# A value copy moved ahead of two shift sums, and three more warm-up multiplies, in a hybrid decoder layer

## What was changed

`y_evac(0)` goes ahead of `shift_sum(0)`, and `shift_sum(1)` goes behind `lo(slot(M_V12))`. In the opening `warm` also runs for the last block of x (k = 7), and for k = 3 it issues three multiplies in place of one.

```diff
@@ -1029,14 +1029,14 @@
             normalise(2)
             normalise(3)
             lo(slot(M_K12))
+            y_evac(0)
             shift_sum(0)
-            shift_sum(1)
-            y_evac(0)
             dve.wait_ge(slot_used, slot(M_K0) + 1)
             for f in range(2):
                 dve.tensor_scalar(k0[:, f, :], banks[K0_BANKS[f]][:, 0:NEAR], 0.125, None, ALU.mult).then_inc(kv_evac, 1)
             lo(slot(M_K12B))
             lo(slot(M_V12))
+            shift_sum(1)
             shift_sum(2)
             shift_sum(3)
             lo(slot(M_V12B))
@@ -1195,11 +1195,10 @@
             for j in range(2):
                 last = pe.matmul(banks[4 + j][:, :], ones[0:1, :], c_first[:, j * T:(j + 1) * T], start=True, stop=True)
             last.then_inc(c_spread, 1)
-            for k in range(KC - 1):
+            for k in range(KC):
                 pe.wait_ge(x_landed[k // 2], 16)
                 pe.wait_ge(sq_ready, k + 1)
-                warm(k, 1)
-            pe.wait_ge(x_landed[KC // 2 - 1], 16)
+                warm(k, 3 if k == 3 else 1)
             pe.wait_ge(sq_used, KC - 1)
             for b in range(TB):
                 last = pe.matmul(banks[7][:, b:b + 1], tmpB[:, 0, b * P:(b + 1) * P], ones[:, 0:1], start=True, stop=True)
```

## The computation

```python
h = modulate(rms_norm(x, norm_ffn1), sh1, sc1)
x = x + 0.5 * gt1 * swiglu(h, ffn1_w_gate, ffn1_w_up, ffn1_w_down)
h = modulate(rms_norm(x, norm_mix), sh2, sc2)
x = x + gt2 * hybrid_mixer(h, ...)          # dilated attention (A) and fox attention (B)
h = modulate(rms_norm(x, norm_ffn2), sh3, sc3)
x = x + 0.5 * gt3 * swiglu(h, ffn2_w_gate, ffn2_w_up, ffn2_w_down)
return rms_norm(x, norm_final)
# in the mixer
y_b = forgetting_attention(q_b, k_b, v_b, f_logit) @ w_branch_b
merged = sigmoid(ga) * y_a + sigmoid(gb) * y_b
```

## The kernel as it stood

| | before |
|---|---|
| time, median of 3 runs | 591.32 us (589.65 to 673.94) |
| profiled execution, its own time | 591.5 us |
| its span (slowest core, 4) | 589.6 us |
| spans of the 8 cores | 584.4 to 589.6 us |
| granted clock of the cores | 0.994 to 0.999 |
| PE busy | 575.8 us (98%) |
| PEld busy | 450.2 us (76%) |
| DVE busy | 309.6 us (53%) |
| ACT busy | 173.8 us (29%) |
| chain that ended last | PE 94%, DMA 2%, DVE 2%, ACT 1% |

### One profiled run, no edit

The page is one execution under the profiler, slowest core; times in us unless marked ns, Lnnn a source line. Parts: engine busy times, 40 slices in busy tenths (PEclk is TensorE's granted clock), DMA queues, the critical chain, the costliest instruction groups (busy, mean ns, idle before and its releaser), DMA issues.

```text
span 589.6 us, 7372 instructions; the slowest of 8 cores (584.4 to 589.6 us)
## 1 busy us (share of the span) xinstructions
PE 575.8 (98%) x3090; PEld 450.2 (76%) x3090; DVE 309.6 (53%) x462; ACT 173.8 (29%) x225; POOL 63.2 (11%) x91
## 2 busy tenths in 40 slices
PE   6899999999999999999999999999999999999996
PEld 3688888888888888888888889995786887743464
DVE  3699477655656556566352415465325758541003
ACT  4444542232232232222122123135024233321011
POOL 0000011110111111111100000002990000000000
PEclk9999999999999999999999999999999999999999
DMA  7999266755745746745643227387999779899993
GB/s 210 333 310 341 103 184 213 262 197 188 278 177 200 274 168 229 267 160 228 240 137 132 98 99 248 166 273 230 326 343 302 297 274 329 318 332 346 345 347 127
DMA packets 26914, 141.97 MB, mean 241 GB/s; under 512 B 3153, under 2 KB 3537, under 8 KB 16770
## 3 DMA queue, kind: packets, MB, share of 16 engines
q1 hardware_dynamic: 18818, 112.14, 55.7%
q0 software_dynamic: 8064, 29.36, 13.7%
HBM read 141.23 MB, written 0.26 MB: 240 GB/s over the span
## 4 chain that ended last, share of the span: by engine, by line
PE 94%; DMA 2%; DVE 2%; ACT 1%; SPq 0%; issue 0%; DVEq 0%; ACTq 0%
PE bank L1162 22%; PE bank L1164 22%; PE bank L1163 22%; PE bank L1310 10%; PE bank L1324 5%; PE bank L1245 2%; PE bank L1244 2%; PE bank L1239 2%; DMA xT<-in_xt 2%; PE bank L1498 1%; PE bank L1418 1%; PE bank L1347 1%; PE bank L1386 1%; DVE tmpA L751 1%; PE bank L1397 0%; PE bank L1180 0%
## 5 line engine op out<-in xcount | busy, mean ns | idle before, releaser
L1162 PE MATMUL bank<-h,whi_lo 128*128 128x512 f32 (+2 forms) x336 | 127.1, 378 | 0.1
L1163 PE MATMUL bank<-h,whi_lo 128*128 128x512 f32 (+2 forms) x336 | 126.5, 376 | 0.0
L1164 PE MATMUL bank<-h,raw_lo 128*128 128x512 f32 x288 | 112.0, 389 | 0.0
L718 DVE TENSOR_TENSOR raw_lo<-raw,whi_lo 128x2048 fp32r<-128x2048 f32 (+1 forms) x32 | 71.2, 2224 | 75.8 <-ACT whi_lo L484 75.8
L763 DVE SCALAR_TENSOR_TENSOR ada_ring<-ada_ring,c_row 128x1024 f32<-128x1024 f32 x56 | 67.6, 1222 | 55.3 <-DMA ada_ring<-in_ada_t 55.3
L484 ACT ACTIVATE whi_lo<-raw 128x2048 fp32r<-128x2048 f32 (+1 forms) x32 | 59.6, 1862 | 116.5 <-DMA raw<-in_w_stream 111.0
L1162 PE MATMUL bank<-hid,whi_lo 128*128 128x512 f32 (+1 forms) x220 | 76.4, 347 | 0.0
L1163 PE MATMUL bank<-hid,whi_lo 128*128 128x512 f32 (+1 forms) x220 | 76.2, 347 | 0.0
L1164 PE MATMUL bank<-hid,raw_lo 128*128 128x512 f32 (+1 forms) x220 | 76.2, 347 | 0.0
L1162 PEld LDWEIGHTS bank<-h,whi_lo 128*128 128x128 f32 x336 | 63.2, 188 | 12.4 <-issue 1.0
L1163 PEld LDWEIGHTS bank<-h,whi_lo 128*128 128x128 f32 x336 | 63.2, 188 | 11.3
(11 more groups left out here) (299 smaller groups left out, 749.4 us busy)
## 6 DMA issues: line engine op xcount, KB each, us to landing
raw<-in_w_stream SPq DMA_DIRECT2D x41, 1024.0 KB, 7.2
ada_ring<-in_ada_t POOLq DMA_DIRECT2D x56, 512.0 KB, 5.1
rawz<-in_w_stream SPq DMA_DIRECT2D x8, 1024.0 KB, 10.0
rawy<-in_w_stream SPq DMA_DIRECT2D x8, 1024.0 KB, 10.6
ada_pro<-in_ada_t SPq DMA_DIRECT2D x7, 1024.0 KB, 9.9
rawx<-in_w_stream SPq DMA_DIRECT2D x7, 1024.0 KB, 9.4
lead<-in_w_stream SPq DMA_DIRECT2D x8, 512.0 KB, 11.1
rawh<-in_w_stream SPq DMA_DIRECT2D x4, 1024.0 KB, 13.9
```

What stands on the lines that cost most here:

```text
L718: dve.tensor_tensor(lo_of(n), raw_of(n), hi_of(n).bitcast(F32), ALU.subtract).then_inc(split_done, 1)
L1162: pe.matmul(out_, a[0], b[0], start=first, stop=False)
L1163: pe.matmul(out_, a[0], b[1], start=False, stop=False)
L1164: return pe.matmul(out_, a[1], b[0], start=False, stop=last)
```

## Expected

The prediction took TensorE to bound the kernel. It set +0.9 + 0.2 us on core 4 against up to 1 us off dipped cores and a few tenths off late-VectorE cores, expecting 591.3 us, within 589.3 to 593.3.

## Timing with the edit

New time over old: 0.9969, so close to no change.

The changed kernel takes 589.15 us in the median, beside 591.26 us for the kernel before in the same rounds: a ratio of 0.9969, 95% interval 0.9959 to 0.998. That is 1.8 us less, small but outside the noise. Each time is that of the slowest of eight cores, and the ratios and the statistics of core spans here leave runs out in which a whole die was slowed down, while the medians keep them.

The account below looks back on a forecast made before the run.

Parts of the forecast that it names:

- the sum for the slowest core: Core 4: +0.9 us in the mixer and +0.2 us in the opening, against up to 1 us off cores that dipped.
- TensorE bounds the kernel: Whole kernel: TensorE is busy 98% of the span, so the change can only open or close short gaps before it.
- The slowest core, 4, showed none: Opening: core 4 showed no dip in the granted clock, so the added multiplies were credited with no gain there.
- The multiplies spare two cores a dip worth 1 us each: Opening, near 12 us: two more multiplies fill an idle stretch and may spare cores 1 and 2 the clock dip.
- The additional multiply at the last block delays the sums of squares by 0.2 us: Opening: this multiply takes at most 1.19 us, moving sums that start at 18.15 by 0.2 us or so.
- The earlier copy gives nothing, since 1.7 us of slack lay behind it: Mixer, slowest core: fox value copies end at 480.60, the branch product reading them starts at 482.28, so no gain.
- Three sums ahead of the next split cost 0.9 us: Mixer: three sums instead of two take 3.95 us, to 490.6; the next split had started at 489.68.
- On late cores up to 1.28 us comes back, and the two roughly cancel: Mixer, cores where VectorE was later than ScalarE at the first split: up to 1.28 us returns, roughly cancelling the cost.
- Which core is slowest changes from run to run.: Across the eight cores: the slowest varies by run, so 591.3 us was expected, no change that counts.

## Review

### Why the prediction missed the gain

The forecast was no change that counts, 591.3 us within 589.3 to 593.3. A change within 2% is what came, but the kernel got 0.31% faster (0.9959 to 0.998), 1.8 us. The measured median, 589.15 us, lies 0.15 us below that range; the ratio applied to the 591.32 us that the prediction started from gives 589.5, just inside. The direction was not foreseen: the sum for the slowest core was 1.1 us of cost, and that the time stayed near the range is owed to every term being small, not to their signs. The main cause of the outcome: the time is that of the unluckiest of eight cores, and the change takes away two kinds of bad luck, a TensorE at half speed in the opening (up to 2.4 us) and a late load in the mixer that held up VectorE's queue (up to 3 us). The mean core gained 0.47 us, the slowest of each run 1.66 us, and the share of cores above 588 us fell from 24% to 2%. Those two sides ran in different sessions; repeated in one session, the change gave the mean core 0.17 us and the slowest 1.31 us, with the ratio at 0.9978 (0.9965 to 0.9992) and the share from 21% to 2%.

- **TensorE bounds the kernel.** Right: 98% busy before and after. The change moved only gaps in front of it.
- **"The slowest core, 4, showed none" (of the dip in the clock).** This is the step that failed. The clock column read 1.00 on core 4, but its sums of squares took 1.84 us and the spread 1.91 us, where a core of the changed kernel took 1.05 and 1.16. Core 4 showed no dip because it hadn't been fast yet: all fourteen records of its multiplies ahead of the sums took 0.63 us or more, where core 5's shortest took 0.38. It was the core that the slow TensorE hurt most: 7.2 us from the first sum of squares to the first lead matmul, where other cores took 5.0. With the seven multiplies of the loop taken out, all eight cores took 7.1 to 7.3 us, the durations were the same slow ones, and the column still read 1.00. The Trainium skill, "TensorE: Matmul & The Clock Gate", section "Seeing it yourself", states that on trn2 the clock's trace events have been observed to be unreliable and asks for a cross-check. These traces agree: the sums took 1.84 us at column 1.00, as long as on another core at 0.50.
- **The multiplies spare two cores a dip worth 1 us each.** The mechanism was right and its size and reach were too small. On the two cores with a visible dip the opening took 1.0 and 1.3 us too long, but 2.2 us on core 4, and 2.0 to 2.4 us on fully slow cores of later runs. In four traced kernels with the added multiplies no core of 32 was slow (4.9 to 5.1 us). In three with before's opening, 10 of 24 ran slow for a part of it and took 6.0 to 7.4 us (an eleventh took 5.3 us with no dip). Slow clock and late data come together there: the seven cores whose sums began after 16.4 us all took 7.0 to 7.4 us, and of the other seventeen three took 6.0 to 6.4. With the added multiplies, four cores began after 16.4 us as well, one at 18.1, and took 5.1 us at most. So the change doesn't remove the late start (3.0 us on core 4), only the slow clock that goes with it. Alone, the multiplies took 0.53 ± 0.44 us (standard error) off the slowest core, which by itself isn't beyond noise; one of those twelve executions had lost 6.7 us on a core to a late weight load, and without it they took 0.90 us off.
- **The additional multiply at the last block delays the sums of squares by 0.2 us.** Too much. On core 4 the sums started 0.05 us after VectorE's last add, where it had been 0.14 us. On core 2 of the changed kernel it was 0.20 us, 0.06 us more than core 4's 0.14.
- **The earlier copy gives nothing, since 1.7 us of slack lay behind it.** Right for core 4, whose load was nearly in time, and wrong for the kernel. On core 2 the load came at 477.12 us, 3.3 us behind the last product of the fox values (473.8), and TensorE waited 1.47 us for the copies. The copies' move alone took 0.70 ± 0.24 us off the slowest core (ratio 0.9987, 0.9976 to 0.9999), about as much as the whole reordering alone (0.60 ± 0.32).
- **Three sums ahead of the next split cost 0.9 us, on top of 0.8 us that TensorE waited already.** The size is nearly right: the stretch of core 4 grew from 49.1 to 49.9 us, with a wait of 0.66 us for that split. The 0.8 us was misread: it was the wait of the weight load, and the matmuls had no gap there before. The price bought no gain that shows: with both halves but without the second sum's move the slowest core was at 587.79 us, beside 587.75 for the whole change.
- **On late cores up to 1.28 us comes back, and the two roughly cancel.** Mis-sized. Copies and sum together are 0.85 + 1.28 = 2.13 us that no longer stand between the late load and the first split. Core 2's stretch fell from 52.1 to 49.9 us with the 0.8 us already paid, and the stretch no longer depended on the load's lateness at all: 49.8 or 49.9 us on 24 of 24 cores, with waits for the load of up to 1.87 us.
- **"Which core is slowest changes from run to run."** Right, and it should have been carried further. Gains and losses were added up on one core and cancelled on average, but a maximum over cores doesn't average: a cost of 0.8 us on fast cores is nearly free, and 2 us off a slow one is kept nearly whole.

Some of the gain comes back at the end, where the last products wait for their weights. On core 5 of the repeated run of the changed kernel:

```profile
574.10 1.95 PE L1323 MATMUL bank<-rawy,hid 128*64 128x256 f32 x16 [0.45 <-DMA rawy<-in_w_stream]
576.98 1.95 PE L1323 MATMUL bank<-rawy,hid 128*64 128x256 f32 x16 [0.94 <-DMA rawy<-in_w_stream]
```

The two waits of 0.45 and 0.94 us had no counterpart on cores 4 and 5 before. From the mixer stretch's end to the last down product (L1324, L1323) it took 86.8 us in the mean over cores before, and 87.1 and 87.4 us in the two traces of the changed kernel. What causes these waits was not tested. They aren't the changed kernel's alone: with only the copies moved one core took 87.8 us, with only the multiplies added one took 87.7, and with only the reordering none of eight took more than 86.8.

### What to carry to other kernels

When a time is the slowest core's, compare the cores stretch by stretch and ask of a change what it does to the worst of them; the slowest core alone tells only its own bad luck. On an engine that works through its program in order, as VectorE does here, put what others wait for ahead of work that waits for a load whose arrival varies; here moving the copies alone did that, and at no cost on the cores whose load was early (49.1 us). Read TensorE's speed from the duration of one known instruction on every core, not only from the clock column.

### What the runs showed of the hardware

- The granted clock in the records doesn't show every slow stretch. With the loop's multiplies left out, the same four records of the multiplies took 2.05 us at column 1.00 as in another kernel at column 0.50, and 1.11 us when fast. In the eight traces the slow stretches that it leaves out are those before TensorE was fast for the first time: on all 56 cores whose loop has multiplies, the first 6 to 14 records of these took over 0.6 us at column 1.00.
- In the opening the clock fell after TensorE had little to do: with only VectorE's order changed, core 0 was 1.39 us busy in one stage of 2 us and idle in the next, and the clock went from 1.00 to 0.50. The idle time just ahead of the sums doesn't settle it alone: in the kernel before it was 0.99 us on cores 1 and 3, and core 1 fell to 0.50 while core 3 stayed at 1.00. With three more multiplies, about 0.6 us each when fast, all 32 traced cores were fast.
- In the middle of the kernel a late weight load left TensorE idle for 4.11 us on one core (from 291.2 us), and it then worked at a granted clock of 0.50 until 300.3 us; together the two cost 6.7 us.
- One 1 MB load in the mixer, issued at 462 to 468 us on each core, came 3.3 us after VectorE could have gone on with the copies on one core of the kernel before, and ahead of that moment on another (at 471.3 us, with the last product of the fox values ending at 472.2).
